# Four edits to a fused decoder trunk: residual, norm arithmetic, output store and the second tile's delta rule

## The diff under test

The weighted residual `ALPHA * x` is written to `acc` ahead of a group's first VectorE row, in place of being added after its last. A norm's full-width scaling is left out; each half now takes (x - mean) * gain and then x * rstd + bias. The output is stored in halves of 512 columns, each after its own last operation. Tile 1's delta rule is laid out by the function that tile 0 uses (35 places where there were 28, in the same stretch), and `gate_out` becomes part of `gated`. Two costs of the model that picks the owner of a row are changed.

```diff
-VECTOR_STEPS = (..., "gate_out", ...)
+VECTOR_STEPS = (..., "gated", ...)
-def second_tile_steps():
-    def both(*kinds):
-        return [(kind, 1, f) for kind in kinds for f in range(2)]
-    out = [both("keys", "after_keys"), [("scaled", 1, 0)], [("scaled", 1, 1)], both("betas"),
-           both("grams", "after_grams") + [("started", 1, 0)], [("flipped", 1, 0)]]
-    for s in range(1, LEVELS):
-        out += [[("masked", 1, s), ("after_masked", 1, s)], [("doubled", 1, s), ("after_doubled", 1, s)]]
-        out += [[("flipped", 1, s)]] if s < LEVELS - 1 else []
-        if s == 4:
-            out[-1] += [("values", 1, 0), ("after_values", 1, 0)]
-    out += [[("carried", 1, 0), ("after_carried", 1, 0)], both("targets"), both("summed", "after_summed"),
-            both("gate_out"), both("gated")]
-    return out
 def output_steps(t):
...
-    return out + both + [[("gate_out", t, 0), ("gated", t, 0)], [("gate_out", t, 1), ("gated", t, 1)]]
+    return out + both + [[("gated", t, 0)], [("gated", t, 1)]]
...
-            places = second_tile_steps()
+            places = [[("keys", 1, 0), ("keys", 1, 1)], [("after_keys", 1, 0), ("after_keys", 1, 1)],
+                      [("scaled", 1, 0), ("betas", 1, 0)], [("scaled", 1, 1), ("betas", 1, 1), ("grams", 1, 0)],
+                      [("after_grams", 1, 0), ("grams", 1, 1)], [("after_grams", 1, 1)]]
+            places += inverse_steps(1, {}) + output_steps(1)
             chain([(float(i == 0), st) for steps in places for i, st in enumerate(steps)], *DELTA_AT)
...
 COST = {
-    "scaled_rows": (0.0, 2.9), "gate_out": (0.0, 2.7), "gated": (0.6, 0.0), "mix_scaled": (0.0, 2.9),
+    "scaled_rows": (0.0, 2.1), "gated": (0.6, 2.5), "mix_scaled": (0.0, 2.1),
...
-                wait_normed(eng, "ffn", 1, t)
-                eng.dma_start(out_d[t * P:(t + 1) * P, :], xtile(t)).then_inc(stored, 16)
+                for s in range(2):
+                    eng.wait_ge(*ps.taken("gb", "ffn", 1, t, 2 + s))
+                    cols = slice(s * SLICE, (s + 1) * SLICE)
+                    eng.dma_start(out_d[t * P:(t + 1) * P, cols], xtile(t)[:, cols]).then_inc(stored, 16)
...
             def scaled_rows(t):
                 rsqrt(mv[:, 1:2], 1, rs_t[:, 8:9], 1.0, LN_EPS)
-                did(eng.tensor_scalar(xt, xt, mv[:, 0:1], rs_t[:, 8:9], ALU.subtract, ALU.mult))
-                did.wait()
             def shifted(which, layer, t):
...
-                    tt(xs, xs, ps.bank(*key), ALU.add if i >= 2 else ALU.mult).then_inc(ps.sem_taken(*key), 1)
+                        ins = eng.scalar_tensor_tensor(xs, xs, rs_t[:, 8:9], ps.bank(*key), ALU.mult, ALU.add)
+                    else:
+                        ins = eng.scalar_tensor_tensor(xs, xs, mv[:, 0:1], ps.bank(*key), ALU.subtract, ALU.mult)
+                    ins.then_inc(ps.sem_taken(*key), 1)
...
                     if n > (group_rows(g - 1, "vector") if g else 0) + 1:
                         eng.wait_ge(vector_rows, n - 1)
-                        ins = eng.scalar_tensor_tensor(acc[:, :], down, w, acc[:, :], ALU.mult, ALU.add)
                     else:
-                        ins = eng.tensor_scalar(acc[:, :], down, w, None, ALU.mult)
-                    ins.then_inc(vector_rows, 1)
+                        did(eng.tensor_scalar(acc[:, :], xtile(g % 2), ALPHA, None, ALU.mult))
+                        did.wait()
+                    eng.scalar_tensor_tensor(acc[:, :], down, w, acc[:, :], ALU.mult, ALU.add).then_inc(vector_rows, 1)
...
-            def with_residual(g):
-                eng.wait_ge(vector_rows, group_rows(g, "vector"))
-                did(eng.scalar_tensor_tensor(acc[:, :], xtile(g % 2), ALPHA, acc[:, :], ALU.mult, ALU.add))
-                did.wait()
             def summed_rows(g):
+                eng.wait_ge(vector_rows, group_rows(g, "vector"))
                 eng.wait_ge(tensor_rows, group_rows(g, "tensor"))
```

More of the change, by code:

```diff
@@ L62, in qkv_blocks @@
     return first, first + 1
-VECTOR_STEPS = ("keys", "scaled", "grams", "started", "masked", "doubled", "values", "carried", "summed", "gate_out",
+VECTOR_STEPS = ("keys", "scaled", "grams", "started", "masked", "doubled", "values", "carried", "summed", "gated",
                 "normed", "mix_summed", "mix_scaled", "mix_shifted", "measured", "scaled_rows", "shifted", "top", "best", "gates", "experts", "shares", "rotated",
@@ L129, in opening_steps @@
     end = flat(output_steps(0))
-    out += end[:-2] + [("begun", 0, 0)] + end[-2:] + [("finished", 0, 0), ("normed", 0, 0)]
+    out += end[:-1] + [("begun", 0, 0)] + end[-1:] + [("finished", 0, 0), ("normed", 0, 0)]
     out += [("mixed", 0, 0)]
@@ L349 @@
     "top": (0.0, 6.8), "best": (0.0, 5.1), "gates": (0.0, 1.6), "experts": (0.0, 4.5), "shares": (0.0, 0.7),
-    "rows": (3.8, 0.0), "measured": (0.0, 1.8), "scaled_rows": (0.0, 2.9), "shifted": (0.0, 2.7),
+    "rows": (3.8, 0.0), "measured": (0.0, 1.8), "scaled_rows": (0.0, 2.1), "shifted": (0.0, 2.7),
     "keys": (3.0, 0.0), "after_keys": (0.0, 1.4), "scaled": (0.0, 5.0), "betas": (0.6, 0.0),
@@ L354 @@
     "values": (1.2, 0.0), "after_values": (0.0, 2.7), "carried": (4.0, 0.0), "after_carried": (0.0, 4.4),
-    "targets": (1.0, 0.0), "summed": (1.0, 0.0), "after_summed": (0.0, 1.5), "gate_out": (0.0, 2.7), "gated": (0.6, 0.0),
+    "targets": (1.0, 0.0), "summed": (1.0, 0.0), "after_summed": (0.0, 1.5), "gated": (0.6, 2.5),
     "begun": (7.0, 0.0), "finished": (7.0, 0.0), "normed": (3.8, 10.0),
-    "spread": (3.8, 0.0), "mix_summed": (0.0, 3.2), "mix_scaled": (0.0, 2.9), "mix_shifted": (0.0, 2.7),
+    "spread": (3.8, 0.0), "mix_summed": (0.0, 3.2), "mix_scaled": (0.0, 2.1), "mix_shifted": (0.0, 2.7),
     "mixed": (2.2, 0.0),
@@ L748, in _ @@
             for t in range(TILES):
-                wait_normed(eng, "ffn", 1, t)
-                eng.dma_start(out_d[t * P:(t + 1) * P, :], xtile(t)).then_inc(stored, 16)
-            eng.wait_ge(stored, 16 * TILES)
+                for s in range(2):
+                    eng.wait_ge(*ps.taken("gb", "ffn", 1, t, 2 + s))
+                    cols = slice(s * SLICE, (s + 1) * SLICE)
+                    eng.dma_start(out_d[t * P:(t + 1) * P, cols], xtile(t)[:, cols]).then_inc(stored, 16)
+            eng.wait_ge(stored, 16 * 2 * TILES)
         @block.gpsimd
@@ L1438, in summed, with gated @@
                     tt(half(od, f), half(od, f), half(MT, f), ALU.add).then_inc(od_sum, 1)
-            def gate_out(t, f):
+            def gated(t, f):
                 if f == 0:
@@ L1460, in scaled_rows @@
             def scaled_rows(t):
-                xt = xtile(t)
                 rsqrt(mv[:, 1:2], 1, rs_t[:, 8:9], 1.0, LN_EPS)
-                did(eng.tensor_scalar(xt, xt, mv[:, 0:1], rs_t[:, 8:9], ALU.subtract, ALU.mult))
-                did.wait()
             def shifted(which, layer, t):
@@ L1656, in step @@
                     summed(a, b)
-                elif kind == "gate_out":
-                    gate_out(a, b)
+                elif kind == "gated":
+                    gated(a, b)
                 elif kind == "normed":
@@ L1786, in _, with summed_rows @@
                 step(*st)
-            def with_residual(g):
+            def summed_rows(g):
                 eng.wait_ge(vector_rows, group_rows(g, "vector"))
-                did(eng.scalar_tensor_tensor(acc[:, :], xtile(g % 2), ALPHA, acc[:, :], ALU.mult, ALU.add))
-                did.wait()
-            def summed_rows(g):
                 eng.wait_ge(tensor_rows, group_rows(g, "tensor"))
@@ L1811, in _ @@
                         add_rows(g - 1, BATCHES - 1)
-                        with_residual(g - 1)
                     for st in steps:
@@ L1817, in _ @@
             add_rows(3, BATCHES - 1)
-            with_residual(3)
             summed_rows(3)
```

## The program it belongs to

```python
def reference(x, ...):
    for layer in range(2):
        h = deltanet_mixer(...) if layer == 0 else dilated_mixer(...)
        x = layer_norm(ALPHA * x + h, ln_mix_g[layer], ln_mix_b[layer])
        f = peer_ffn(x, ...)
        x = layer_norm(ALPHA * x + f, ln_ffn_g[layer], ln_ffn_b[layer])
    return x

def layer_norm(x, g, b):
    mu = jnp.mean(x, -1, keepdims=True)
    var = jnp.mean(jnp.square(x - mu), -1, keepdims=True)
    return (x - mu) * lax.rsqrt(var + LN_EPS) * g + b

def peer_ffn(x, ...):      # 8 heads, 16 experts a head for every token
    ...
    u = jnp.take(u_tab, idx, axis=0)
    act = gelu(jnp.einsum('thkd,td->thk', u, xb))
    vsel = jnp.take(v_tab, idx, axis=0)
    return jnp.einsum('thk,thkd->td', gate * act, vsel)
```

## Where the time went without the edit

| what | value |
|---|---|
| median of 3 runs | 1867.44 us (1861.14 to 1869.49) |
| profiled execution, its own time | 1869.82 us |
| its span | 1868.0 us |
| busy: PE / DVE / ACT / POOL | 1447.7 / 1341.0 / 525.2 / 666.9 us |
| moved by DMA | 688.16 MB, mean 368 GB/s |
| gathered rows (q0) | 536.90 MB |
| rows added by VectorE / TensorE | 202 / 310 |

### Its profile

The page is one execution under the profiler, slowest core; times in us unless marked ns, Lnnn a source line. Parts: engine busy times, 40 slices in busy tenths (PEclk is TensorE's granted clock), DMA queues, the critical chain, the costliest instruction groups (busy, mean ns, idle before and its releaser), DMA issues. The chain is left out here.

```text
span 1868.0 us, 16282 instructions
## 1 busy us (share of the span) xinstructions
PE 1447.7 (78%) x4946; PEld 801.6 (43%) x4946; DVE 1341.0 (72%) x2935; ACT 525.2 (28%) x1429; POOL 666.9 (36%) x516
## 2 busy tenths in 40 slices
PE   8978856788885887697877788778889688676754
PEld 7766544544433443443343353444344344332211
DVE  2544368687897885685677897487678778778777
ACT  3211123233322221351251322152143123232321
POOL 0000032444453533343243434245235343555552
PEclk9999878999988999899898888899899788888876
DMA  5330198999999999999999999999999999999995
GB/s 200 122 156 25 57 423 350 357 401 387 402 401 422 412 422 424 423 409 425 423 402 424 400 422 415 424 392 403 426 422 406 422 395 403 422 410 421 421 421 242
DMA packets 86950, 688.16 MB, mean 368 GB/s; under 512 B 9664, under 2 KB 9920, under 8 KB 12624
## 3 DMA queue, kind: packets, MB, share of 16 engines
q0 software_dynamic: 73728, 536.90, 70.4%
q1 hardware_dynamic: 13136, 150.21, 19.3%
HBM read 686.03 MB, written 1.05 MB: 368 GB/s over the span
## 5 line engine op out<-in xcount | busy, mean ns | idle before, releaser
L767 POOL DMA_INDIRECT ring<-peer_uv,idx x512 | 666.7, 1302 | 1172.7 <-PE banks L1082 560.9
L1082 PE MATMUL banks<-ring,diag 128*128 128x512 f32 x1240 | 663.5, 684 | 262.7 <-ACT diag L1288 243.3
L1705 DVE CUSTOM_DVE_ANT_0 ring<-ring,x_rows 128x1024 f32<-128x1024 f32 x512 | 611.9, 1222 | 244.1 <-DMA ring<-peer_uv,idx 240.4
L1082 PEld LDWEIGHTS banks<-ring,diag 128*128 128x128 f32 x1240 | 253.8, 216 | 616.2 <-ACT diag L1288 330.4
L962 PE MATMUL banks<-wbuf,xT 128*128 128x512 f32 x576 | 283.0, 652 | 62.2 <-DMA wbuf<-shared_w_kv 35.3
L1718 DVE SCALAR_TENSOR_TENSOR acc<-ring,wts,acc 128x1024 f32<-128x1024 f32 x198 | 253.8, 1282 | 14.7 <-ACT wts L1277 6.2
L1272 ACT ACTIVATE gel<-dots 128x2 f32<-128x2 f32 x256 | 51.7, 202 | 704.5 <-DVE dots L1705 704.2
L790 PE MATMUL banks<-xT,wbuf 128*128 128x128 f32 (+1 forms) x1344 | 202.7, 314 | 16.0 <-DMA wbuf<-peer_w_query 14.6
L962 PEld LDWEIGHTS banks<-wbuf,xT 128*128 128x128 f32 x576 | 118.4, 210 | 215.0 <-issue 144.8
L790 PEld LDWEIGHTS banks<-xT,wbuf 128*128 128x128 f32 x1344 | 190.4, 200 | 35.9 <-issue 14.8
L1108 ACT ACTIVATE arena<-banks 128x512 f32<-128x512 f32 (+2 forms) x128 | 74.1, 597 | 340.3 <-PE banks L962 263.9
(11 more groups left out here) (145 smaller groups left out, 952.6 us busy)
## 6 DMA issues: line engine op xcount, KB each, us to landing
wbuf<-shared_w_kv SPq DMA_DIRECT2D x24, 2048.0 KB, 12.3
wbuf<-peer_w_query SPq DMA_DIRECT2D x15, 2048.0 KB, 14.3
wbuf<-attn_w_q SPq DMA_DIRECT2D x12, 2048.0 KB, 12.7
wbuf<-dn_w_in SPq DMA_DIRECT2D x8, 2048.0 KB, 8.2
ring<-peer_uv,idx POOLq DMA_INDIRECT x512, 12.0
wbuf<-attn_w_out SPq DMA_DIRECT2D x4, 2048.0 KB, 11.7
ring<-dn_w_out SPq DMA_DIRECT2D x2, 2048.0 KB, 15.0
sub_keys_t<-peer_sub_keys SPq DMA_DIRECT2D x16, 256.0 KB, 7.7
```

The costliest lines, as they stand in the source:

```text
L767: eng.indirect_dma_start(row(q), None, uv_tab[g // 2], bass.IndirectOffsetOnAxis(ap=idx[:, at:at + 1], axis=0))\
L1082: ins = eng.matmul(banks[:, c * SLICE:(c + 1) * SLICE], lhsT=diag[:, at:at + P], rhs=row(q)[:, D + c * SLICE:D + (c + 1) * SLICE], start=f ...
L1705: eng.tensor_tensor_reduce(up, up, xtile(g % 2), 1.0, 0.0, ALU.mult, ALU.add, dots[:, k:k + 1]).then_inc(dotted, 1)
```

## A guess before measuring

The gather was taken to bound most of the span, except the program's ends and the first row group. Gains of 6 + 2.4 + 0.7, about 9 us, led to 1858.5 us, range 1850 to 1868.

## On the chip

New time over old: 0.9966, so close to no change.

| | before | changed |
|---|---|---|
| median of 20 runs | 1866.64 us (1861.14 to 1871.01) | 1859.79 us (1855.32 to 1866.59) |
| span of the profiled execution | 1868.0 us | 1858.7 us |
| first dot product to group 0's sum | 389.2 us | 384.0 us |
| last dot product to the end | 17.85 us | 15.33 us |

The ratio is 0.9966, 95% interval 0.9957 to 0.9975: 6.9 us less by the medians. In the two profiled executions group 0 is 5.2 us shorter, the tail 2.5 us, and the rest of the difference of 9.3 us lies in the groups between. Over all traces of this study group 2 varies from 445.3 to 454.3 us though no kernel changed a place in it, so one trace's middle groups decide nothing (445.3 and 454.3 us come from two kernels whose code for group 2 is the same).

What follows compares the result with a forecast made beforehand.

Steps and rivals of the forecast that it cites:

- The time: Whole kernel: 1858.5 us, range 1850 to 1868, from a gain of about 9 us.
- The chance of 0.45 on more than 0.5%: Whole kernel: faster by over 0.5% had chance 0.45, within 0.5% 0.43, slower 0.12.
- Gather-bound over most of the span: From 590 us to the last rows: DMA share 1.00 at 409 to 424 GB/s, so VectorE work removed becomes idle time.
- About 6 us won in group 0: First row group: about 6 of 24 us of lost transfer won back, a judgement, since the ring covers short waits.
- Where it is won: 350 to 450 us: VectorE's 25.4 us of waits, in 10, for products sharing its place; later readers avoid most.
- 14 of 24 us: 300 to 350 us: 299 GB/s against 420, some 14 us of transfer lost; another 10 from 350 to 550 us.
- Residual, scaling, half operations and store: End: residual 1.22 and scaling 0.81 us leave, half operations keep roughly 2.48, stored halves give some 0.4; together 2.4 us.
- 0.7 us in the opening: Opening of the program: its norm gives 0.7 us more.
- The new scaling before a group's first VectorE row: Before each group's first row: costs less than 1.5 us a group, hidden under the gather for the most part.
- The strongest way to the other side: TensorE's waits for VectorE delay its row sums some 1.8 us in each of 12 places; kernel ends near 1880 us.

## Review

### Why the prediction was right in its time and wrong about the place

The main cause of the measured 6.9 us (ratio 0.9966, 0.9957 to 0.9975) is that the new places keep VectorE's readers of TensorE's products out of the place of the product, in group 0, the first row group, and there above all in the front of tile 1's delta rule (the keys and grams products), less in the six levels behind it (the masked and doubled products). With only the front's readers put back into the product's place, every product at its position and every gathered row added by the same engine (its owner), the ratio to the kernel before was 1.0003 (0.9986 to 1.0021) and the gather fell from 367 to 300 GB/s between 300 and 350 us. With only the levels' readers put back it was 0.9988 (0.9974 to 1.0002); that edit also moved four of VectorE's row sums by a place. The two are not additive: 0.37% and 0.22% are more than the whole 0.34%. Their intervals overlap, and the whole change was timed on another occasion, so that the front weighs more is likely, not shown. It rests on single traces: group 0 took 390.3 us with the front's readers back, 386.3 with the levels' readers back, 384.0 in the whole change.

What the readers' places do is seen in the front: VectorE made no dot product for 14.2 us in the kernel before, 6.3 us in the changed one, 13.3 us with the front's readers put back. In the kernel before GpSimd issued no gather for 9.0 us there, and the DMA moved 25 GB/s from 305 to 310 us. Only 6.3 of the 14.2 us are waits for TensorE. The new places also set dot products between pieces of VectorE's own work, and no run told that apart from the waits.

Point by point:

- The time: 1858.5 us forecast, 1859.8 measured. The forecast took about 9 us off the 1867.4 us of three runs; over 20 runs the kernel before took 1866.6 and the change gave 6.9, so the gain was put some 2 us too high, and a base that was 0.8 us high hid part of it. That it came so near is in part luck, as the next points show. The chance of 0.45 on more than 0.5% was the larger one; the outcome lies within 0.5%.
- Gather-bound over most of the span, with the first row group below its rate: held. Group 0 went from 389.2 to 384.0 us while VectorE's busy time in it stayed (308.7 and 309.9 us) and its idle time fell from 80.5 to 74.1.
- About 6 us won in group 0, called a judgement: near. The layout alone measured 0.9975, which is 4.7 us (interval 1.7 to 7.7).
- Where it is won: this step failed. The prediction rested it on VectorE's waits of 25.4 us in the masked and doubled steps between 350 and 450 us, though its own numbers put the larger loss, 14 of 24 us, at 300 to 350 us. Moving those readers one place later in the old layout (and with them two of VectorE's row sums) took 26 of 32 us of waits away between 350 and 550 us and left the time where it was (0.9996, 0.9984 to 1.0009), while the front still moved only 315 GB/s and VectorE waited 21.1 us for rows instead. In the changed layout, though, waits in these steps did cost: the 0.22% above, with 22 us of them back from 350 to 450 us. The waits of the front are only 4.8 + 1.4 + 2.9 us, but VectorE has hardly any other idle time there from 291 to 340 us: it runs the choice of experts, scaling and dot products back to back, so nothing makes them up. This reading fits the traces; it is not shown against the other, that the unbroken stretches of VectorE's own work cost as much. Moving the front's readers alone in the old layout, positions held, was not run.
- Residual, scaling, half operations and store, 2.4 us together: 2.52 us in the trace (1.26 + 0.85 - 0.24 + 0.65). The half operations grew by 0.24 us, the store gave 0.65 where 0.4 was taken. The sync engine still waited 1.7 us for half as much data, where it had waited 2.3. The Trainium skill, "DMA: Bandwidth & Descriptors", section "Anatomy of one DMA — SWDGE (gpsimd) path", says of that path that a transfer has a fixed cost of about 2 us, most of it the receipt of the last write and not the setup. This store goes out from the sync engine; its trace fits in that a large part of the wait did not shrink with the data, but no run here tells receipt from setup.
- This gain could not be shown in a whole kernel: with the residual, norm and store edits alone the ratio was 1.0014 (0.9995 to 1.0034), though the same 2.5 us were missing from its tail. What ate them stays open. That 4.7 and 2.5 make up about the measured difference is bookkeeping; the edits are not independent of the layout.
- 0.7 us in the opening: the norm there took 6.4 us for 7.0, from the start of its statistics on, but the first dot product began at 245.08 us for 244.86. The mixer's last residual sum ahead of that norm began at 201.73 us in some traces and at 203.83 in others, also in kernels that leave the opening as it is (203.84), which hides 0.6 us.
- The new scaling before a group's first VectorE row, under 1.5 us a group and mostly hidden: 0.69 us in each of the four groups; what it costs the kernel was not measured by itself.
- The strongest way to the other side, TensorE waiting for VectorE ahead of its row sums, 1880 us: the waits came (13.6 us from 350 to 450 us, where the kernel before had 0.6), and the kernel ended faster all the same.

Two results stay unexplained, so what is shown of the front holds within the changed layout only. The new levels alone, put into the kernel before, gained 0.32% (0.9968, 0.9950 to 0.9987), no less than the whole layout's 0.25%, though their front was as before and their trace shows no shorter group 0 (390.8 us for 389.2); and the new front alone lost 0.22% (1.0022, 1.0006 to 1.0038). Both change how many places there are, and so the positions of most steps and the owners of some rows. In the whole change the owners do not give the gain: with those of the kernel before it measured 0.9945 (0.9930 to 0.9959). So positions may be worth some tenths of a per cent either way; that is argued, and which position matters was not tried.

### What to carry to other kernels

In a static schedule, try putting a product and its reader on another in-order engine into different places, and start where the reading engine is busy without a break: putting such readers back there brought some 8 us of waits and cost about 0.37%, while 26 us taken away in a stretch where the engine then waited for data instead gave nothing. Look for the longest stretch in which the engine that frees the buffers frees none (here 14.2 us, then 6.3), whether waits or its own work fill it. Before crediting a wait, ask what the engine would do with the time; if the answer is "wait for the DMA", the gain is small until the bottleneck upstream is gone. Adding a place moves the other steps too: the new front alone came out 0.22% slower. So isolate a coupling with all positions and owners held.

### What the runs showed of the hardware

A `scalar_tensor_tensor` over 128 x 512 with a PSUM operand and a column as scalar took 2.72 us for four, where four `tensor_tensor` of that size took 2.48. The store of 256 KB was waited for 1.7 us, that of 512 KB 2.3 us. The gather ran at 409 and 424 GB/s in two stretches between 590 and 670 us of the kernel before, and at 25 GB/s for 5 us after 9.0 us without a new gather. Stretches that nothing in the kernels distinguishes (group 2) still differed by up to 9 us between single traces.
